# The values of the first sample, groups 5 to 8, moved ahead of the first running sums of branch A

## The chip, the core and the metric

The kernel runs on one core of a Trainium2 chip. Its engines are TensorE (PE, with its weight loads as PEld), VectorE (DVE), ScalarE (ACT), GpSimd (POOL) and SyncE (SP). Each takes its own instructions in the order in which the program gives them, and they meet only at semaphores. Transfers run on 16 DMA engines; POOL issues the gathers from the paged caches, SP most of the others. The metric is the device time of one execution in microseconds (us), median of several; lower is better.

## What is computed

One decoder layer runs for a prompt of 512 rows and for 8 samples of one row each. Attention has two branches; the place of this change is where branch A's prompt heads, branch A's samples and branch B's prompt heads are worked on together. Cut to that:

```
# branch A, prompt: 8 heads, strictly causal ("stick breaking")
z = q @ k.T * SCALE + bias                        # per head
later = reverse_cumsum(log_keep) - log_keep       # sums over later keys
a = exp(log_sigmoid(z) + later);  o = a @ v
# branch A, sample b of 8: the same over 4096 cached keys, 32 pages of 128
k_past = cache_k[page_table];  v_past = cache_v[page_table]
o = a @ v_past                                    # all 8 heads at once
# branch B, prompt: windowed softmax, three groups of 4 heads
p = softmax(q @ k.T * SCALE + slope * distance);  o = p @ v
# then: gates, branch outputs, w_o, residual, routed experts, final norm
```

## The kernel before

The program is a list of stages (prepare, project, attend, merge, route, experts, finish), each a block in which every engine has its own list. The change lies in attend, in PE's list. That list is written out by hand, and its order is the order of the work; the seven other samples and heads go through a loop over h from 1 to 7.

In attend, h counts two things at once: a head of the prompt in branch A, and a sample. For the prompt head, `score(h)` writes q.k to PSUM (`at_zp`); DVE's `first(h)` scales it out to SBUF (line 884), DVE and ACT make the softplus from it, line 896 being the last step; `sums(h)` multiplies that by triangles of ones into the same PSUM tile (line 746); DVE's `less(h)` takes the sums off (line 901). `score(h + 1)` writes the tile that `less(h)` reads, so it waits for it. `out` makes the head's output. The same softplus buffer serves every head.

For the sample, `values(h, g)` with g from 0 to 7 multiplies the weights `at_w` of sample h by one group of cached values, 4 pages or 1 MB, summing all eight groups into one PSUM tile `at_vp` (line 773). `columns(h)` turns the finished sum into a column. The groups come through `ring`, five slots of 1 MB. POOL gathers group n into slot n mod 5 as soon as the group five earlier has been multiplied (line 205, `ring_used`), and `values` waits until its group has landed (`ring_in`). The first five groups of sample 0 (g from 0 to 4) are gathered in the stage before; the sixth to the eighth (g 5, 6, 7) can be asked for only when slots come free in attend. Then follow the groups of sample 1, in the same ring.

For branch B, `score_b(n, g)` makes a group's scores (line 792), and `turn` and `mix` are the later steps. SP moves the samples' old keys and values of branch B to the outputs in pieces (`shift`), in attend one for each sample, and waits for all groups of the sample before (`used_all`).

Of the kernel before, what the change touches and what calls it, by code (L numbers as in the profile page):

```python
# [46 lines left out]
GROUPS_K = PAGES // GP  # L47
# [146 lines left out]
def column(g, r):  # L194

    return (GROUPS_K - 1 - g) * ROWS_K + (ROWS_K - 1 - r)
# [417 lines left out]
def attend(k):  # L614
# [26 lines left out]
    def pieces(qb):  # L641

        out, at = [], 0
        for g in range(NG):
            lo = FIRST[g](qb)
            out.append((lo, at, (qb + 1 - lo) * P))
            at += out[-1][2]
        return out

    def width(qb):  # L650
        return sum(w for _, _, w in pieces(qb))

    def blocks_of(qb):
        return [(g, lo + n) for g, (lo, _, w) in enumerate(pieces(qb)) for n in range(w // P)]
# [7 lines left out]
    with ExitStack() as ctx:  # L662
# [30 lines left out]
        def b_rows(slot, g, tile):  # L693
            return k.qk[slot % 2 * HD:(slot % 2 + 1) * HD, tile + 2 * g + slot // 2, :]
# [6 lines left out]
        with nc.Block() as block:  # L701
# [27 lines left out]
            def _(pe):  # L729
                def score(h):  # L730
                    if h >= 1:
                        pe.wait_ge(s["less"], h)
                    for kb in range(NB):
                        n = SEQ - kb * P
                        last = pe.matmul(zp[:, OFF[kb]:OFF[kb] + n], qk_rows(h, 1)[:, kb * P:(kb + 1) * P],
                                         qk_rows(h, 0)[:, kb * P:SEQ], start=True, stop=True)
                    last.then_inc(s["scored"], 1)

                def sums(h):
                    pe.wait_ge(s["soft"], h + 1)  # L740
                    if h >= 2:
                        pe.wait_ge(s["y_kept"], h - 1)
                    for kb in range(NB):
                        for kb2 in range(kb, NB):
                            n, at = SEQ - kb2 * P, OFF[kb] + (kb2 - kb) * P
                            last = pe.matmul(zp[:, at:at + n], k.const("later_eq" if kb2 == kb else "ones"),  # L746
                                             soft[:, OFF[kb2]:OFF[kb2] + n], start=(kb2 == kb),
                                             stop=(kb2 == NB - 1), skip_group_check=True)
                    last.then_inc(s["summed"], 1)
# [15 lines left out]
                def values(h, g):  # L765
                    n = N_GROUPS + h * GROUPS_K + g
                    if g == 0:
                        pe.wait_ge(s["w_laid"], h + 1)
                        if h >= 1:
                            pe.wait_ge(s["col_kept"], h)  # L770
                    pe.wait_ge(k.ring_in[n % RING], 16 * (n // RING + 1))
                    for r in range(ROWS_K):
                        last = pe.matmul(vp[r * PAD:(r + 1) * PAD, :], wt[:, h % 2, column(g, r), :],  # L773
                                         k.ring[:, n % RING, r * WA:(r + 1) * WA], start=(g == 0),
                                         stop=(g == GROUPS_K - 1))
                    last.then_inc(k.ring_used[n % RING], 1)
# [8 lines left out]
                def score_b(n, g):  # L785
                    j, qb = PAIRS[n]
                    lo, _, w = pieces(qb)[g]
                    if n or g:
                        pe.wait_ge(s["biased"], n * NG + g)
                    for i in range(2):  # L790
                        slot = 2 * j + i
                        last = pe.matmul(sps[:, i, 0:w], b_rows(slot, g, Q_TILE)[:, qb * P:(qb + 1) * P],
                                         b_rows(slot, g, K_TILE)[:, lo * P:lo * P + w], start=True, stop=True)
                    last.then_inc(s["b_scored"], 1)
# [41 lines left out]
                values(0, 2)  # L836
                values(0, 3)
                score_b(0, 2)
                sums(0)
                values(0, 4)  # L840
                values(0, 5)
                score(1)
                values(0, 6)
                values(0, 7)
                for h in range(1, HA):
                    sums(h)
                    columns(h - 1)
# [25 lines left out]
                n = HA - 1  # L873
# [7 lines left out]
            def _(dve):  # L881
# [29 lines left out]
                def bias(n, g):  # L911
                    j, qb = PAIRS[n]
                    _, at, w = pieces(qb)[g]
                    if n == 0 and g == 0:
                        dve.wait_ge(tables_in, 16)
                    if n >= 2 and g == 0:
                        dve.wait_ge(s["turned"], lots_before[n - 1])
                    dve.wait_ge(s["b_scored"], n * NG + g + 1)
                    for i in range(2):
                        c = g * SLOTS_B + 2 * j + i  # L920
                        last = dve.scalar_tensor_tensor(sc[:, n % 2, i, at:at + w], rel[:, g, SEQ - w:SEQ],
                                                        k.const("slope")[:, c:c + 1], sps[:, i, 0:w], ALU.mult,
                                                        ALU.add)
                    last.then_inc(s["biased"], 1)
# [1114 lines left out]
```

## Time and profile before

| | |
|---|---|
| median of 3 runs | 1336.58 us (1331.49 to 1340.64) |
| the profiled execution | 1337.21 us, of which the span from first to last instruction is 1335.3 us |
| PE busy | 1124.9 us (84% of the span) |
| DVE, ACT, POOL busy | 585.5, 246.1, 278.9 us |
| mean granted TensorE clock | 0.936 of full speed |
| mean DMA rate | 341 GB/s |

All times within the execution are counted from the start of the span. Attend's first matmul starts at 385.68 us. "Idle before" is the time an engine stood still ahead of a row, and the arrow names what ended it. A busy PE need not be a PE at its peak. The clock is a share of full speed: 1.00 stands for 2.4 GHz and 0.50 for 1.2 GHz. DMA share is the mean busy share of the 16 DMA engines. The time from issue to landing of a transfer counts from the start of the issuing instruction.

### The profile page before, as it was taken

The page shows a single profiled execution, that of the slowest core. Times are in us where ns is not written, and L with a number is a line of the kernel's source. Part 1 is how long each engine was busy: PE and PEld are TensorE (multiplying, and loading weights), DVE is VectorE, ACT ScalarE, POOL GpSimd, SP SyncE. Part 2 cuts the span into 40 slices and gives each one's busy share as a digit, 9 for nine tenths or more (in the row PEclk, how much of TensorE's full clock was granted, in tenths as well). Part 3 has the DMA queues.
Part 4 walks back from the last instruction along what each step waited for, and adds up shares of the span by engine and source line. Part 5 has one row for each costly group of instructions (what it writes and reads, how often), then busy time and mean ns, then how long its engine had stood idle before and what let it go on. Part 6 is the DMA issues. An engine that isn't in the chain of part 4 may idle for free. (4 is left out here: it accounts for less than half of the span.)

```text
span 1335.3 us, 13696 instructions
## 1 busy us (share of the span) xinstructions
PE 1124.9 (84%) x5474; PEld 662.4 (50%) x5474; DVE 585.5 (44%) x738; ACT 246.1 (18%) x399; POOL 278.9 (21%) x205
## 2 busy tenths in 40 slices
PE   3999999999987999979999629988887878877770
PEld 2877888888854454436555313333333333333330
DVE  3089999999965647425521341111111111111115
ACT  2022111210324535420021101111111111111112
POOL 1035454545312323300000001111111111111110
PEclk9999999999988999989999759999989999899995
DMA  6969999999837999989783398999999999999935
GB/s 192 378 231 387 372 389 381 403 400 410 310 142 266 361 424 410 406 339 345 221 256 106 149 410 329 402 410 407 405 404 405 410 402 409 404 404 406 406 154 207
DMA packets 104342, 455.71 MB, mean 341 GB/s; under 512 B 13613, under 2 KB 45661, under 8 KB 57445
## 3 DMA queue, kind: packets, MB, share of 16 engines
q1 hardware_dynamic: 72469, 301.43, 58.3%
q0 software_dynamic: 24176, 144.13, 27.6%
q10 hardware_dynamic: 7632, 9.25, 2.0%
q8 instruction: 45, 0.74, 0.2%
q14 instruction: 20, 0.16, 0.0%
HBM read 442.10 MB, written 65.44 MB: 380 GB/s over the span
## 5 line engine op out<-in xcount | busy, mean ns | idle before, releaser
L505 PE MATMUL proj_ps<-hT,w_slots 128*128 128x260 f32 x1472 | 330.9, 385 | 3.3 <-PEq L305 2.4
L1836 PE MATMUL ex_gp<-raw,ex_xT 128*64 128x512 f32 x1024 | 257.8, 651 | 81.3 <-DMA raw<-in_w_up_e 78.9
L505 PEld LDWEIGHTS proj_ps<-hT,w_slots 128*128 128x128 f32 x1472 | 278.6, 191 | 53.7 <-issue 10.3
L1836 PEld LDWEIGHTS ex_gp<-raw,ex_xT 128*64 128x64 f32 x1024 | 85.1, 148 | 230.2 <-issue 225.8
L205 POOL DMA_INDIRECT ring<-in_cache_k_a,run_sb x64 | 140.7, 2199 | 192.9 <-DVE scores L573 164.0
L1788 DVE TENSOR_TENSOR ex_hm<-ex_sg,ex_gp 64x512 f32<-64x512 f32 x32 | 21.7, 679 | 355.5 <-ACT ex_sg L1767 355.5
L566 DVE TENSOR_TENSOR ring<-ring,q_rep 128x2048 f32<-128x2048 f32 x64 | 145.9, 2282 | 42.2 <-ACT q_rep L550 41.1
L573 DVE TENSOR_REDUCE scores<-ring 128x32 f32<-128x2048 f32 x64 | 145.8, 2280 | 0.0
L1738 POOL DMA_INDIRECT pair_rows<-ex_yg,ex_to x32 | 29.6, 925 | 419.3 <-PE ex_xp L1822 415.8
L1851 PE MATMUL ex_yp<-raw,ex_hmT 128*64 128x512 f32 x512 | 116.0, 592 | 0.5 <-DVE ex_hmT L1803 0.5
L205 POOL DMA_INDIRECT ring<-in_cache_v_a,run_sb x64 | 72.6, 1134 | 166.5 <-PE at_vp L773 148.0
L1767 ACT ACTIVATE ex_sg<-ex_gp 64x512 f32<-64x512 f32 x32 | 19.0, 594 | 334.6 <-PE ex_gp L1836 334.6
L773 PE MATMUL at_vp<-ring,at_w 128*32 128x512 f32 x512 | 68.9, 626 | 11.9 <-DMA ring<-in_cache_v_a,run_sb 11.9
L1851 PEld LDWEIGHTS ex_yp<-raw,ex_hmT 128*64 128x64 f32 x512 | 42.3, 137 | 67.5 <-issue 66.9
L1161 PE MATMUL mg_ps<-mg_wo,mg_mix 128*128 128x512 f32 (+1 forms) x160 | 71.2, 600 | 0.2 <-DVE mg_mix L1328 0.2
L1795 DVE COPY ex_yg<-ex_yp 64x512 f32<-64x512 f32 x32 | 21.9, 683 | 67.8 <-PE ex_yp L1851 67.8
L1822 PEld LDWEIGHTS ex_xp<-consts_sb,ex_xg 64*128 64x128 f32 x264 | 31.6, 200 | 38.1 <-issue 38.1
L746 PE MATMUL at_zp<-at_soft,consts_sb 128*128 128x128 f32 (+3 forms) x160 | 38.9, 400 | 9.0 <-DVE at_soft L896 8.0
L1161 PEld LDWEIGHTS mg_ps<-mg_wo,mg_mix 128*128 128x128 f32 (+1 forms) x160 | 27.0, 173 | 39.3 <-issue 39.2
L1822 PE MATMUL ex_xp<-consts_sb,ex_xg 64*128 64x64 f32 x264 | 36.1, 278 | 11.9 <-DMA ex_xg<-h_rows,ex_from 11.9
L1719 POOL DMA_DIRECT2D ex_opened<-in_g_final x2 | 1.1, 569 | 209.3 <-POOLq L1479 209.3
L528 ACT ACTIVATE stage<-proj_ps 128x520 f32<-128x520 f32 x26 | 15.7, 604 | 155.0 <-PE proj_ps L505 154.6
(257 smaller groups left out, 985.9 us busy)
## 6 DMA issues: line engine op xcount, KB each, us to landing
raw<-in_w_gate_e SPq DMA_DIRECT2D x64, 1024.0 KB, 29.1
raw<-in_w_up_e SPq DMA_DIRECT2D x64, 1024.0 KB, 29.1
raw<-in_w_down_e SPq DMA_DIRECT2D x64, 1024.0 KB, 29.5
o_kvs<-in_cache_kv_b SPq DMA_DIRECT2D x39, 1024.0 KB
w_slots<-in_w_in SPq DMA_DIRECT2D x23, 1024.0 KB, 13.6
qk<-in_cache_kv_b ACTq DMA_DIRECT2D x36, 128.0 KB, 3.1
gate_rows<-stage ACTq DMA_DIRECT2D x16, 260.0 KB, 7.1
mg_wo<-in_w_o SPq DMA_DIRECT2D x1, 4096.0 KB, 25.1
```

Of the source, the lines that this page charges most:

```text
L205: pool.indirect_dma_start(k.ring[:, n % RING, :], None, runs, bass.IndirectOffsetOnAxis(ap=k.run[:, i:i + 1], axis=0), bounds_check=runs.s ...
L505: last = pe.matmul(pp[:, j, half, 0:H], w[:, m % W_PARTS, c, j * P:(j + 1) * P], k.hT[:, c, half * H:(half + 1) * H], start=(c == 0), stop ...
L566: dve.tensor_tensor(v, v, qrep[:, n // GROUPS_K, :].unsqueeze(1).to_broadcast([P, ROWS_K, WA]), ALU.mult).then_inc(multiplied, 1)
L573: dve.tensor_reduce(k.scores[:, b, :, at:at + ROWS_K].rearrange("p h r -> p r h")[:, ::-1], k.ring[:, n % RING, :].rearrange("p (r h d) -> ...
L746: last = pe.matmul(zp[:, at:at + n], k.const("later_eq" if kb2 == kb else "ones"), soft[:, OFF[kb2]:OFF[kb2] + n], start=(kb2 == kb), stop ...
L773: last = pe.matmul(vp[r * PAD:(r + 1) * PAD, :], wt[:, h % 2, column(g, r), :], k.ring[:, n % RING, r * WA:(r + 1) * WA], start=(g == 0), ...
L1161: last = pe.matmul(ps[0:r, n % 2, :], mixT[:, c, b * P:b * P + r], wo[:, c, h * 512:(h + 1) * 512], start=(c == 0), stop=(c == KC - 1))
L1738: pool.indirect_dma_start(k.io["pairs"], bass.IndirectOffsetOnAxis(ap=to_row[:, j, :], axis=0), yg[:, j, :], None, bounds_check=2 * TOK - ...
L1795: dve.tensor_copy(yg[:, j, 0:512], yp[0:SLOT, j]).then_inc(s["y_kept"], 1)
L1822: last = pe.transpose(xp[:, c, :], v[:, c, :], k.const("ident", SLOT)[:, 0:SLOT])
L1836: last = pe.matmul(gp[at:at + SLOT, j], xT[:, c, :], raw[:, slot, c1 * FF:(c1 + 1) * FF], start=(c == 0), stop=(c == KC - 1))
L1851: last = pe.matmul(yp[h * SLOT:(h + 1) * SLOT, j], hmT[:, c, :], raw[:, slot, o:o + 512], start=(c == 0), stop=(c == FC - 1))
```

## The change

Ahead of the loop, `values(0, 4)` to `values(0, 7)` stood in two pairs, one after `sums(0)` and one after `score(1)`. Now all four stand ahead of `sums(0)`. Nothing else in the text differs, and no other engine's list changes; the numbers of later lines fall by two.

```diff
                 values(0, 3)
                 score_b(0, 2)
+                for n in range(4, GROUPS_K):
+                    values(0, n)
                 sums(0)
-                values(0, 4)
-                values(0, 5)
                 score(1)
-                values(0, 6)
-                values(0, 7)
                 for h in range(1, HA):
                     sums(h)
```

In PE's list, ahead of `sums(0)`, the difference reads as follows (`at_vp` is the tile of `values`, `at_sp` that of `score_b`, `at_zp` that of `score` and `sums`; `ring_in3` and so on are the landings in the slots, `at_soft` the finished softplus):

```order
 L792 MATMUL at_sp<-qk 128x512 [waits at_biased]
 L792 MATMUL at_sp<-qk 128x512
+L773 MATMUL at_vp<-ring,at_w 32x512 [waits ring_in3]
+L773 MATMUL at_vp<-ring,at_w 32x512 x3
+L773 MATMUL at_vp<-ring,at_w 32x512 [waits ring_in4]
+L773 MATMUL at_vp<-ring,at_w 32x512 x3
+L773 MATMUL at_vp<-ring,at_w 32x512 [waits ring_in0]
+L773 MATMUL at_vp<-ring,at_w 32x512 x3
+L773 MATMUL at_vp<-ring,at_w 32x512 [waits ring_in1]
+L773 MATMUL at_vp<-ring,at_w 32x512 x3
 L746 MATMUL at_zp<-at_soft,consts_sb 128x512 [waits at_soft]
 L746 MATMUL at_zp<-at_soft,consts_sb 128x384
```

Four groups, each with a wait for a landing, now stand between the last branch B score of the first head and the first sums.

Still in PE's list, between `sums(0)` and `sums(1)`, where the four groups stood (`at_less` is DVE's end of `less(0)`):

```order
-L773 MATMUL at_vp<-ring,at_w 32x512 [waits ring_in3]
-L773 MATMUL at_vp<-ring,at_w 32x512 x3
-L773 MATMUL at_vp<-ring,at_w 32x512 [waits ring_in4]
-L773 MATMUL at_vp<-ring,at_w 32x512 x3
 L735 MATMUL at_zp<-qk 128x512 [waits at_less]
 L735 MATMUL at_zp<-qk 128x384
 L735 MATMUL at_zp<-qk 128x256
 L735 MATMUL at_zp<-qk 128x128
-L773 MATMUL at_vp<-ring,at_w 32x512 [waits ring_in0]
-L773 MATMUL at_vp<-ring,at_w 32x512 x3
-L773 MATMUL at_vp<-ring,at_w 32x512 [waits ring_in1]
-L773 MATMUL at_vp<-ring,at_w 32x512 x3
```

The second scores now follow the first sums with nothing between them, and the second sums follow the second scores with nothing between them.

## Rows read from the trace of the kernel before

**Rows 1.** The page, slices of the span: PE in tenths, then DMA share.
```profile
PE   3999999999987999979999629988887878877770
...
DMA  6969999999837999989783398999999999999935
```

**Rows 2.** Windows (us): busy time and count by engine, clock, DMA share, GB/s.
```profile
400.00:405.00 5.00, 5.00 (x35) 2.89 (x33) 4.61 (x5) 2.06 (x3) 0.00 (x0) 1.00 1.00 401
420.00:425.00 5.00, 5.00 (x36) 3.81 (x34) 1.86 (x3) 0.78 (x2) 0.00 (x0) 0.93 0.09 39
480.00:500.00 20.00, 19.37 (x141) 10.18 (x134) 9.03 (x20) 9.72 (x15) 7.28 (x8) 1.00 1.01 422
620.00:640.00 20.00, 20.00 (x72) 13.11 (x72) 12.34 (x24) 0.00 (x0) 0.00 (x0) 1.00 0.91 313
```

**Rows 3.** Timeline of PE: start, length, operation, [idle before it <- what ended it].
```profile
396.53 1.13 PE L792 MATMUL at_sp<-qk 64*128 64x512 f32 x4
398.59 4.60 PE L746 MATMUL at_zp<-at_soft,consts_sb 128*128 128x512 f32 x20 [0.93 <-DVE at_soft L896]
403.12 1.92 PE L773 MATMUL at_vp<-ring,at_w 128*32 128x512 f32 x16
404.98 2.42 PE L735 MATMUL at_zp<-qk 64*128 64x512 f32 x8
...
416.33 6.73 PE L746 MATMUL at_zp<-at_soft,consts_sb 128*128 128x512 f32 x20 [7.08 <-DVE at_soft L896]
```

**Rows 4.** Timeline of DVE, same columns.
```profile
403.23 1.49 DVE L901 TENSOR_TENSOR at_z<-at_z,at_zp 128x1280 f32<-128x1280 f32 x1 [0.32 <-PE at_zp L746]
...
407.44 1.55 DVE L884 TENSOR_SCALAR at_z<-at_zp,b_sb_sb 128x1280 f32<-128x1280 f32 x1 [1.79 <-PE at_zp L735]
...
415.38 0.90 DVE L896 TENSOR_TENSOR at_soft<-at_soft,consts_sb 128x128 f32<-128x128 f32 x4
```

**Rows 5.** Timeline of POOL, the issues of the value gathers, same columns.
```profile
392.99 0.99 POOL L205 DMA_INDIRECT ring<-in_cache_v_a,run_sb  x1 [37.18 <-PE at_vp L773]
394.54 0.99 POOL L205 DMA_INDIRECT ring<-in_cache_v_a,run_sb  x1 [0.56 <-issue]
396.56 1.91 POOL L205 DMA_INDIRECT ring<-in_cache_v_a,run_sb  x1 [1.03 <-PE at_vp L773]
398.77 0.99 POOL L205 DMA_INDIRECT ring<-in_cache_v_a,run_sb  x1 [0.30 <-issue]
405.01 1.10 POOL L205 DMA_INDIRECT ring<-in_cache_v_a,run_sb  x1 [5.25 <-PE at_vp L773]
...
426.17 0.99 POOL L205 DMA_INDIRECT ring<-in_cache_v_a,run_sb  x1 [14.16 <-PE at_vp L773]
```

**Rows 6.** Landings: issues at 392.99, 394.54, 396.56, then all of the ring.
```profile
DMA to landing us min/median/max: 5.6/5.6/5.6
...
DMA to landing us min/median/max: 6.8/6.8/6.8
...
DMA to landing us min/median/max: 7.7/7.7/7.7
...
DMA to landing us min/median/max: 5.5/9.7/17.3
```

**Rows 7.** Windows of 1 us around two falls of the clock.
```profile
413.00:414.00 1.00, 0.00 (x0) 0.00 (x0) 0.14 (x1) 0.98 (x2) 0.00 (x0) 0.93 0.87 352
...
420.00:421.00 1.00, 1.00 (x5) 0.83 (x4) 0.00 (x0) 0.00 (x0) 0.00 (x0) 0.66 0.39 164
577.00:578.00 1.00, 0.85 (x8) 0.16 (x8) 0.00 (x0) 0.00 (x0) 0.00 (x0) 0.85 1.02 418
581.00:582.00 1.00, 1.00 (x9) 0.45 (x8) 0.17 (x1) 0.86 (x4) 0.00 (x0) 0.95 1.00 410
```

**Rows 8.** Timeline of PE, its waits for gathers near the end.
```profile
573.44 1.07 PE L773 MATMUL at_vp<-ring,at_w 128*32 128x512 f32 x8 [1.11 <-DMA ring<-in_cache_v_a,run_sb]
577.14 1.46 PE L773 MATMUL at_vp<-ring,at_w 128*32 128x512 f32 x8 [2.64 <-DMA ring<-in_cache_v_a,run_sb]
```

## The prediction

> **What bounds the kernel now.** I read the slices of the page first, for what fills each part. PE is busy nearly throughout up to the middle of the span, with the DMA engines low at the twelfth slice and again from the 21st to the 23rd, and then, in the experts, the DMA engines stand at 8 or 9 tenths up to the 38th [rows 1]. The windows then show what bounds the stage of the change. In the thick of attend (480 to 500 us) DMA share is 1.01 and PE is busy 19.37 of 20 us: both are full. But at 420 to 425 us the DMA engines moved 39 GB/s at a share of 0.09, while PE was busy [rows 2]. So there is a point early in attend at which every gather that could be asked for has landed, and that point splits the stage in two. What lies behind it starts from a full ring and repeats as it is, only earlier or later. After attend PE is full (20.00 of 20 us at 620) [rows 2], and in the experts the DMA engines are [rows 1]. All of that is started by attend's end, so a shift of attend's end shifts the end of the kernel.
>
> Next I read the timeline of PE from 396 us, to see what decides when the second half begins. `sums(0)` starts at 398.59 after 0.93 us of idle, ended by DVE's line 896, the softplus. Two groups of values take 403.12 to 404.98, `score(1)` starts there, then two more groups, and then PE stands still for 7.08 us, again until line 896, and `sums(1)` starts at 416.33 [rows 3]. That is a chain: `sums(0)`, DVE's `less(0)` at 403.23, `score(1)`, DVE's `first(1)` at 407.44 right behind the end of `score(1)`, ACT's softplus, line 896 from 415.38 for 0.90 us, `sums(1)` [rows 3, 4]. The four groups of values are inside this chain only as filling: PE had no other work. POOL in turn waits 14.16 us, until 426.17, for PE to free a slot, which `values(1, 0)` behind `sums(1)` does [rows 5]. So both halves of the machine, PE and the gathers, start again from `sums(1)`. Whatever moves `sums(1)` moves everything behind it.
>
> **The change part by part.** (1) PE now runs `values(0, 4)` to `values(0, 7)` ahead of `sums(0)`. The last branch B score starts at 396.53 and takes 1.13, so PE is free at 397.66 [rows 3]. Two groups take 1.86 us (403.12 to 404.98), one 0.93 [rows 3]. Group 4 was gathered long before. Were all four there, they would end at 397.66 + 4 x 0.93 = 401.4, and `sums(0)` would slip by 2.8 us from 398.59.
>
> (2) They are not all there. POOL asks for groups 5, 6 and 7 at 392.99, 394.54 and 396.56, when `values(0, 0)` to `values(0, 2)` have freed their slots [rows 5], and nothing ahead of that point moves. They take 5.6, 6.8 and 7.7 us from issue to landing [rows 6]: they land at 398.6, 401.3 and 404.3. In the old order nobody noticed, since group 5 was wanted at about 404 and group 7 only behind `score(1)`, which ends at 407.4 [rows 3]. In the new order PE does group 4 until 398.6 and group 5 until 399.6, waits 1.7 us, does group 6 until 402.3, waits 2.0 us, and does group 7 from 404.3 to 405.2. The softplus that `sums(0)` needs has been ready since 398.5. So `sums(0)` starts at 405.2 instead of 398.59, **6.6 us later**. What hides this? Nothing: queued behind the waiting matmuls on PE is `sums(0)`, and for it wait DVE's `less(0)`, `score(1)` and the whole chain above.
>
> (3) What is given back: between the sums and `score(1)` two groups are gone. Before, `score(1)` came 404.98 - 398.59 = 6.39 us after the start of `sums(0)`. Now it waits for `less(0)` alone, which starts 4.64 us after the start of `sums(0)` and takes 1.49 [rows 3, 4]; with 0.05 us from DVE's end to PE (416.28 to 416.33), that is 6.18. **The credit is 0.2 us.** The two groups behind `score(1)` lay in the 7.08 us wait and give nothing back; the wait grows to about 8.9 us.
>
> (4) The gathers for sample 1 are asked for earlier. The first of these that the change moves was issued at 405.01; now its slot is free at 398.6, and POOL, which has another issue from 398.77 for 0.99 us and 0.30 us between two issues, comes to it at 400.06 [rows 5], 5.0 us earlier. The others move by about as much, and so does SP's piece of `shift`, which waits for all of sample 0. I cost this at nothing: the ring holds five groups, all of them landed by 420 to 425 us already before the change [rows 2], and the first slot comes free behind `sums(1)`, now later. The hole in the transfers only gets longer.
>
> On the DMA engines, full at 480 to 500 us, there is a rule that speaks for this change. The Trainium skill, Perfetto Trace Analysis, Optimization Strategy, says to take the most contended resource, find the gaps on it, find the semaphore it waits for and make that come sooner; here that would be `ring_used`, and it does come sooner. By the rule the sum would be 5.0 us less than before; by the rows of (4) it is nothing, and the rule is weighed again as the first rival.
>
> (5) The clock of PE. Before, it fell in the 7.08 us wait (0.93 at 413 to 414) and rose only within `sums(1)` (0.66 at 420 to 421) [rows 7], and those sums took 6.73 us where `sums(0)` took 4.60 [rows 3]: 2.13 us. In the new order that wait is longer and this loss stays, or at best goes (-2.1, were `sums(1)` to run at full speed). New are the two waits ahead of `sums(0)`, 1.7 and 2.0 us with one group between. The nearest rows are two such waits near the end of attend, 1.11 and 2.64 us with one group between [rows 8]: there the clock fell (0.85 at 577 to 578) and was back at 581 to 582 (0.95) [rows 7]. From these shares it fell at 577.7 and rose at 581.1, 3.4 us at half speed, 1.7 us lost. If the clock instead held, the term is 0; if it fell for all of `sums(0)`, it is 2.1 us. I take 1.7, because the waits there add up to 3.75 us and here to 3.7.
>
> **The sum**: 6.6 - 0.2 + 1.7 = +8.1 us, with ends at +6.6 - 0.2 - 2.1 = +4.3 and +6.6 - 0.2 + 2.1 = +8.5. On the profiled execution's own 1337.21 us that is 1345.3. That execution lies 0.6 us above the median of the three runs, 1336.58, so for the median I forecast 1344.7, rounded to **1344.5 us**, or 0.6% slower.
>
> **The rivals.** *The gathers bound the stage and gain.* Place: POOL's issues from 405.01 on. If attend's length were set by transfers alone, an issue 5.0 us earlier would end it 5.0 us earlier: 1331.6 us. For it speaks the DMA share of 1.01 at 480 us, against it the share of 0.09 at 420 us and POOL's 14.16 us wait for PE. It is what the page's rule on the most contended resource would give. It decides if `sums(1)` is not later than before, that is, if groups 5 to 7 cost PE no wait and the four groups lie elsewhere than in front of the softplus. Chance 0.10.
>
> *The loads are there.* The landing of a gather may be earlier than these rows show, as none but one value is known for each. Without the waits only (1) and (3) are left: 2.8 - 0.2 = +2.6, 1339.2 us. It also stands for the case that the change hardly does what it says. Against it: 5.5 us is the shortest landing of all gathers [rows 6], and group 7 cannot be asked for earlier than its slot is free. Chance 0.08.
>
> *The landing is late, and the loss is over 1%.* The gathers' landings range from 5.5 to 17.3 us with a median of 9.7 [rows 6]. Now that POOL asks for sample 1's groups while group 7 is still under way, they share the 16 engines. Were group 7 to take 17.3 us, `sums(0)` would be 9.6 us later still: 1354.1. Over 1% (13.4 us) begins where it takes 13.0 us instead of 7.7. Against it: the later gathers are queued behind it, and at 400 to 405 us the engines were at a share of 1.00 already before the change [rows 2] and group 7 landed in 7.7 us. Chance 0.06.
>
> **How the numbers follow.** The forecast (groups wait, `sums(0)` slips by 5 to 8 us, all behind it shifts) has a chance of 0.76. About 1% is what a measurement of this kernel can tell from no change: the three runs lie between 1331.49 and 1340.64, 0.7% apart. The range reaches from 1337 to 1352 us: the forecast's +4.3 to +8.5 with half the spread of the runs (4.6 us) on either side would be 1336.3 to 1349.7; I leave the lowest 0.7 us out, since the loss of the clock in `sums(1)` hardly goes, and add 2 us above for a landing somewhat later than 7.7. That holds the loads-are-there case too and leaves out the gain and most of the late landing. Faster by over 1% asks for 13 us, which no case gives: 0.02. Slower by over 1%: most of the late landing and a twentieth of the forecast by spread, 0.09. Within 1%: 0.89.
>
> **What would show it.** In the profile after, PE has waits ended by DMA ahead of two of the four groups, and `sums(0)` starts near 405 us; `score(1)` follows `less(0)` with no values between; PE's wait ahead of `sums(1)` is about 9 us; the hole in the transfers is some 6 us longer; from `sums(1)` on all rows stand 6 to 9 us later, to the end. The steps are wrong if `sums(0)` starts before 402, if group 7 lands after 407, or if the shift seen at `sums(1)` shrinks on the way to attend's end. The prediction is wrong if PE or the gathers catch up behind `sums(1)`, by a slack that I don't see.

## The result, and the profile after

The changed kernel takes 1347.69 us (median of 9 runs, 1344.17 to 1351.51) against 1336.58 for the kernel before (9 runs too): ratio 1.0081, with a 95% interval of 1.0064 to 1.0099, that is 8.6 to 13.2 us more. The profiled execution took 1351.51 us, the slowest of the nine, with a span of 1349.7; I therefore read the loss stage by stage, and not from the two spans.

The timeline of PE in the changed kernel answers to [rows 3]. Its first row is attend's first matmul, which stood at 385.68 us before; line numbers above the loop are unchanged.

```profile
386.15 4.29 PE L735 MATMUL at_zp<-qk 64*128 64x512 f32 x7 [3.23 <-PEq L425]
...
398.06 1.07 PE L773 MATMUL at_vp<-ring,at_w 128*32 128x512 f32 x8
399.91 1.06 PE L773 MATMUL at_vp<-ring,at_w 128*32 128x512 f32 x8 [0.79 <-DMA ring<-in_cache_v_a,run_sb]
403.58 1.93 PE L773 MATMUL at_vp<-ring,at_w 128*32 128x512 f32 x8 [2.61 <-DMA ring<-in_cache_v_a,run_sb]
406.06 1.94 PE L773 MATMUL at_vp<-ring,at_w 128*32 128x512 f32 x8 [0.55 <-DMA ring<-in_cache_v_a,run_sb]
407.93 5.69 PE L746 MATMUL at_zp<-at_soft,consts_sb 128*128 128x512 f32 x20
415.20 2.91 PE L735 MATMUL at_zp<-qk 64*128 64x512 f32 x8 [1.58 <-DVE at_z L899]
427.04 6.37 PE L746 MATMUL at_zp<-at_soft,consts_sb 128*128 128x512 f32 x20 [8.94 <-DVE at_soft L894]
```

After the four `values` groups (398.06 to 406.06) come `sums(0)`, `score(1)`, `sums(1)`. Three of the groups waited for their gathers: 0.79, 2.61 and 0.55 us. Counted from attend's first matmul, to take out where the stage begins, `sums(0)` starts at 21.78 us against 12.91 before (+8.87), `score(1)` at 29.05 against 19.30 (+9.75) and `sums(1)` at 40.89 against 30.65 (+10.24). The wait ahead of `sums(1)` grew from 7.08 to 8.94 us. The last two groups of values and the first 2.2 us of `sums(0)` ran at half speed, as the windows below show.

POOL's issues answer to [rows 5], same columns: the gather of group 7, the first of sample 1's that comes earlier, and the one that waits for `values(1, 0)`.

```profile
397.03 0.99 POOL L205 DMA_INDIRECT ring<-in_cache_v_a,run_sb  x1 [0.62 <-issue]
...
399.94 0.99 POOL L205 DMA_INDIRECT ring<-in_cache_v_a,run_sb  x1 [0.47 <-issue]
...
436.51 0.99 POOL L205 DMA_INDIRECT ring<-in_cache_v_a,run_sb  x1 [26.70 <-PE at_vp L773]
```

The first is at 10.88 us from attend's first matmul, exactly as before (396.56 - 385.68). The second is at 13.79 us where its counterpart (405.01) was at 19.33, 5.5 us earlier; 5.0 was worked out. And it bought nothing that these rows show: POOL's wait for `values(1, 0)` grew from 14.16 to 26.70 us. The landings of groups 5, 6 and 7, in the order of [rows 6]:

```profile
DMA to landing us min/median/max: 5.7/5.7/5.7
DMA to landing us min/median/max: 8.1/8.1/8.1
DMA to landing us min/median/max: 9.0/9.0/9.0
```

Group 7 took 9.0 us where the profile before had shown 7.7. The windows of the changed kernel (columns as in rows 2) show the clock and the hole in the transfers:

```profile
403.00:404.00 1.00, 0.42 (x4) 0.20 (x8) 0.88 (x2) 0.06 (x1) 0.00 (x0) 0.67 1.01 401
410.00:411.00 1.00, 1.00 (x5) 0.68 (x4) 0.00 (x0) 0.00 (x0) 0.00 (x0) 0.92 1.06 434
416.00:417.00 1.00, 1.00 (x4) 0.56 (x3) 0.08 (x1) 0.89 (x1) 0.00 (x0) 0.99 0.95 401
...
430.00:431.00 1.00, 1.00 (x5) 0.70 (x4) 0.00 (x0) 0.00 (x0) 0.00 (x0) 0.68 0.00 0
420.00:425.00 5.00, 0.00 (x0) 0.00 (x0) 0.99 (x2) 4.36 (x4) 0.00 (x0) 0.50 0.02 7
```

The third and the second figure from the end of the last row, a clock of 0.50 and a DMA share of 0.02, say that from 420 to 425 us both PE's clock and the transfers were down. From the other shares, the clock was at half speed from 403.3 to 410.2 and again from 417.0 to 430.6.

Behind `sums(1)` everything is later by about the same. The timeline of PE in the kernel before, `sums(2)`, `sums(7)` and merge's first matmul:

```profile
445.05 4.60 PE L746 MATMUL at_zp<-at_soft,consts_sb 128*128 128x512 f32 x20
...
563.02 4.60 PE L746 MATMUL at_zp<-at_soft,consts_sb 128*128 128x512 f32 x20
...
599.98 6.22 PE L1143 MATMUL mg_ps<-oT,qk 128*128 128x260 f32 x16 [0.63 <-PEq L701]
```

and in the changed kernel:

```profile
455.39 4.60 PE L746 MATMUL at_zp<-at_soft,consts_sb 128*128 128x512 f32 x20
...
574.54 4.60 PE L746 MATMUL at_zp<-at_soft,consts_sb 128*128 128x512 f32 x20
...
611.00 5.70 PE L1141 MATMUL mg_ps<-oT,qk 128*128 128x260 f32 x16 [0.63 <-PEq L701]
```

That is +10.3, +11.5 and +11.0 us, or +9.9, +11.1 and +10.6 from attend's first matmul.

### The profile page after: what moved, and what is told of

Read it like the earlier page. It is cut to its first block and busy times, and to the rows that moved or that the text cites. A ratio compares the mean times of both kernels' runs of the same rounds, so it can differ in the third digit from the quotient of the medians.

```text
span 1349.7 us, 13696 instructions
## 1 busy us (share of the span) xinstructions
PE 1140.9 (85%) x5474; PEld 667.9 (49%) x5474; DVE 585.5 (43%) x738; ACT 246.0 (18%) x399; POOL 274.9 (20%) x205
## 5 line engine op out<-in xcount | busy, mean ns | idle before, releaser
L1834 PE MATMUL ex_gp<-raw,ex_xT 128*64 128x512 f32 x1024 | 265.4, 668 | 73.8 <-DMA raw<-in_w_up_e 72.0
## 6 DMA issues: line engine op xcount, KB each, us to landing
w_slots<-in_w_in SPq DMA_DIRECT2D x23, 1024.0 KB, 12.5
mg_wo<-in_w_o SPq DMA_DIRECT2D x1, 4096.0 KB, 25.5
```

The costliest lines, as they stand in the source:

```text
L1834: last = pe.matmul(gp[at:at + SLOT, j], xT[:, c, :], raw[:, slot, c1 * FF:(c1 + 1) * FF], start=(c == 0), stop=(c == KC - 1))
```

## The experiments

Times are medians of several runs, except that before_again and after_again are one run each. "Second sums" is the start of `sums(1)`, counted from attend's first matmul, in the one profiled execution of each.

| kernel | ratio to before (95%) | us against before | second sums, us |
|---|---|---|---|
| before | | | 30.65 |
| before_again | | one run | 30.87 |
| changed | 1.0081 (1.0064 to 1.0099) | +11.1 | 40.89 |
| after_again | | one run | 41.03 |
| e1_one | 1.0000 (0.9984 to 1.0017) | 0 | 30.53 |
| e2_three | 1.0054 (1.0032 to 1.0075) | +7.2 | 37.65 |
| e3_wait | 1.0083 (1.0055 to 1.0111) | +11.1 | 40.24 |
| e4_work | 1.0014 (0.9998 to 1.0030) | +1.9 | 33.02 |
| e5_held | 1.0066 (1.0041 to 1.0092) | +8.8 | 40.82 |
| e6_warm | 1.0078 (1.0050 to 1.0106) | +10.4 | 42.03 |
| e7_fill | 0.9978 (0.9956 to 1.0001) | -2.9 | 32.41 |
| e8_fill3 | 0.9966 (0.9950 to 0.9982) | -4.6 | 30.45 |
| e8_again | 0.9957 (0.9937 to 0.9977) | -5.8 | 31.41 |

Theory "landing": PE waits, in front of the first sums, for groups 5 to 7 to land. Rivals: "work", the groups' own multiplications in front of the sums, and "gathers", the earlier gathers of sample 1 crowding the rest.

**e1_one**, one group ahead.

```diff
                 score_b(0, 2)
+                values(0, 4)
                 sums(0)
-                values(0, 4)
                 values(0, 5)
```

> Only group 4 (landed in the stage before) moves ahead of the first sums; groups 5 to 7 stay where they were. Theory 'landing' (the loss is PE waiting for groups 5 to 7 to land, in front of the sums): the group fits into the 0.93 us for which PE waited there anyway, so 0 us (-1 to +1) against before. Rival 'work' (the loss is the work of the groups ahead of the sums, each alike): a quarter of 11 us, +2.8. Rival 'gathers' (the loss is that sample 1's gathers are issued earlier and crowd group 7 and each other): one gather of four moves, about +2.

No difference, and PE's timeline says why:

```profile
383.25 3.83 PE L735 MATMUL at_zp<-qk 64*128 64x512 f32 x7 [3.23 <-PEq L425]
...
396.24 4.60 PE L746 MATMUL at_zp<-at_soft,consts_sb 128*128 128x512 f32 x20
...
413.78 6.66 PE L746 MATMUL at_zp<-at_soft,consts_sb 128*128 128x512 f32 x20 [7.08 <-DVE at_soft L896]
```

The group went into the wait that was there: `sums(0)` starts at 12.99 us from attend's first matmul, against 12.91 before. One quarter of the work costs nothing, against "work" (+2.8). The time, 0 us (-2.1 to 2.3), doesn't exclude the 2 us of "gathers".

**e2_three**, three groups ahead.

```diff
                 score_b(0, 2)
+                values(0, 4)
+                values(0, 5)
+                values(0, 6)
                 sums(0)
-                values(0, 4)
-                values(0, 5)
                 score(1)
-                values(0, 6)
                 values(0, 7)
```

> Groups 4, 5 and 6 ahead of the sums, group 7 behind the second scores. Landing: the sums wait for group 6 instead of group 7, which lands 2.5 to 3 us earlier; the sums start at 402 to 404.5, +4 to +7 against before in the end, the clock's part included. Work: three quarters of 11, +8. Gathers: three of four moved, +8.

Measured +7.2 us (4.3 to 10.0), just above what "landing" gave; "work" and "gathers" (+8) fit as well. The timeline of PE shows the place:

```profile
383.22 3.82 PE L735 MATMUL at_zp<-qk 64*128 64x512 f32 x7 [3.23 <-PEq L425]
...
400.35 1.47 PE L773 MATMUL at_vp<-ring,at_w 128*32 128x512 f32 x8 [2.91 <-DMA ring<-in_cache_v_a,run_sb]
401.75 5.85 PE L746 MATMUL at_zp<-at_soft,consts_sb 128*128 128x512 f32 x20
...
420.87 6.52 PE L746 MATMUL at_zp<-at_soft,consts_sb 128*128 128x512 f32 x20 [7.07 <-DVE at_soft L896]
```

The wait is for group 6, 2.91 us, and the sums start right behind it, 5.6 us later than before.

**e3_wait**, the wait without the move.

```diff
                 score_b(0, 2)
+                n = N_GROUPS + GROUPS_K - 1
+                pe.wait_ge(k.ring_in[n % RING], 16 * (n // RING + 1))
                 sums(0)
```

> The order of before, with one wait added on PE ahead of the first sums, for the landing of group 7; no work moves, and sample 1's gathers come later than in the changed kernel, not earlier. Landing: sums at 404 to 406, +6 to +7.5, and the clock falls in the wait, another 1 to 2: +7 to +10. Work: 0, as no work stands ahead of the sums. Gathers: 0, as none is issued earlier.

+11.1 us (7.4 to 14.9): as much as the whole change, with no group moved and no gather issued earlier. Both rivals had 0; the landing theory had +7 to +10.

```profile
382.01 3.00 PE L735 MATMUL at_zp<-qk 64*128 64x512 f32 x7 [3.23 <-PEq L425]
...
401.78 7.32 PE L746 MATMUL at_zp<-at_soft,consts_sb 128*128 128x512 f32 x20 [7.85 <-DMA ring<-in_cache_v_a,run_sb]
...
422.25 7.33 PE L746 MATMUL at_zp<-at_soft,consts_sb 128*128 128x512 f32 x20 [7.08 <-DVE at_soft L898]
```

One of its windows within the first sums:

```profile
406.00:407.00 1.00, 1.00 (x4) 0.70 (x4) 0.00 (x0) 0.00 (x0) 0.00 (x0) 0.50 0.00 0
```

In PE's timeline the sums wait 7.85 us for the gather of group 7 and start 6.9 us later than before; they then run in 7.32 us instead of 4.60, since the clock is at half speed up to 407.3 (0.84 in the window from 407 to 408). 6.9 + 2.7 = 9.6 us is the whole delay of the second sums (40.24 - 30.65). The parts are not those of the changed kernel, where `sums(0)` slips by 8.87, as group 7 has still to be multiplied, and runs only 1.09 us longer.

**e4_work**, the work without the wait: group 4 is multiplied four times, so the first sample's sum is not the reference's.

```diff
+                def values(h, g, times=1):
...
-                    for r in range(ROWS_K):
+                    for r in list(range(ROWS_K)) * times:
...
                 score_b(0, 2)
+                values(0, 4, times=4)
                 sums(0)
-                values(0, 4)
-                values(0, 5)
                 score(1)
+                values(0, 5)
```

> Group 4 is multiplied four times ahead of the sums (it counts four times in the first sample's sum), groups 5 to 7 follow behind the second scores: the changed kernel's work in front of the sums without a wait for a landing. Landing: sums slip by 2.8, credit 0.2: +2.6 (2 to 3.5), no fall of the clock ahead of the sums. Work: +11. Gathers: 0 to +1, sample 1's gathers move little.

+1.9 us (-0.3 to 4.0). The second sums are 2.4 us late, of which the sums' own slip is 2.6 (15.48 against 12.91), in PE's timeline:

```profile
383.45 3.82 PE L735 MATMUL at_zp<-qk 64*128 64x512 f32 x7 [3.23 <-PEq L425]
...
395.36 3.64 PE L773 MATMUL at_vp<-ring,at_w 128*32 128x512 f32 x32
398.93 4.60 PE L746 MATMUL at_zp<-at_soft,consts_sb 128*128 128x512 f32 x20
...
416.47 7.11 PE L746 MATMUL at_zp<-at_soft,consts_sb 128*128 128x512 f32 x20 [6.23 <-DVE at_soft L896]
```

The groups run back to back into `sums(0)`, at full speed. So the work is worth what was worked out for it; the rest is the wait and, in it, the clock.

**e5_held**, the changed kernel with sample 1's gathers held back.

```diff
                 for n in range(N_GROUPS + RING, 2 * N_GROUPS):
+                    if n == N_GROUPS + GROUPS_K:
+                        pool.wait_ge(k.ring_in[(n - 1) % RING], 16 * ((n - 1) // RING + 1))
                     load_group(k, pool, "cache_v_a", n)
```

> The changed kernel, but POOL issues sample 1's gathers only when group 7 has landed. Landing: groups 5 to 7 land as in the changed kernel, within 0.5 us of 5.7, 8.1 and 9.0 us from issue, the ring is full again long before sample 1 is wanted, and the time is the changed kernel's, +10 to +12 against before. Gathers: group 7 lands about 1.3 us earlier after its issue (7.7 us, as before the change) or more, and 1.5 us or more of the loss are back.

+8.8 us (5.5 to 12.3). The time alone doesn't exclude that 1.5 us came back. The trace decides: POOL's timeline has the issue of group 7 and the held one behind it:

```profile
394.64 0.99 POOL L205 DMA_INDIRECT ring<-in_cache_v_a,run_sb  x1 [0.69 <-issue]
404.38 0.99 POOL L205 DMA_INDIRECT ring<-in_cache_v_a,run_sb  x1 [8.75 <-DMA ring<-in_cache_v_a,run_sb]
```

The DMA view gives the landing of group 7:

```profile
DMA to landing us min/median/max: 9.0/9.0/9.0
```

9.0 us, as in the changed kernel, with nothing of sample 1 under way; and the second sums come at 40.82 against 40.89. Up to there the earlier gathers neither help nor harm.

**e6_warm**, small matmuls in PE's waits.

```diff
+                def warm(times):
+                    for _ in range(times):
+                        pe.matmul(op[:, 0:SEQ // 2], k.const("ident"), k.qk[:, 0, 0:SEQ // 2], start=True, stop=True)
+
-                for n in range(4, GROUPS_K):
-                    values(0, n)
+                values(0, 4)
+                warm(1)
+                values(0, 5)
+                warm(5)
+                values(0, 6)
+                warm(3)
+                values(0, 7)
                 sums(0)
```

> The changed kernel with nine small matmuls (128 x 256, identity, into a PSUM tile that is overwritten later) in PE's waits for groups 5, 6 and 7, so that PE is not idle there. Landing with its clock term: the sums start where they do in the changed kernel or up to 1 us earlier, run at full speed (4.6 instead of 5.7 us), as do the second scores: 1.5 to 2.5 us of the loss come back, +8.5 to +9.5 against before. If the clock plays no part: +11, or more by the matmuls that overrun.

+10.4 us (6.7 to 14.2): nothing that can be told from the changed kernel. PE's timeline:

```profile
384.50 4.39 PE L735 MATMUL at_zp<-qk 64*128 64x512 f32 x7 [3.23 <-PEq L425]
...
406.47 1.06 PE L773 MATMUL at_vp<-ring,at_w 128*32 128x512 f32 x8 [1.31 <-DMA ring<-in_cache_v_a,run_sb]
407.46 4.60 PE L746 MATMUL at_zp<-at_soft,consts_sb 128*128 128x512 f32 x20
413.64 3.95 PE L735 MATMUL at_zp<-qk 64*128 64x512 f32 x8 [1.58 <-DVE at_z L908]
426.53 7.01 PE L746 MATMUL at_zp<-at_soft,consts_sb 128*128 128x512 f32 x20 [8.94 <-DVE at_soft L903]
```

The window in which the clock falls:

```profile
414.00:415.00 1.00, 1.00 (x3) 0.35 (x2) 0.52 (x3) 0.45 (x1) 0.00 (x0) 0.69 1.01 426
```

`sums(0)` did run at full speed, 4.60 instead of 5.69 us. But then `score(1)` took 3.95 instead of 2.91 and `sums(1)` 7.01 instead of 6.37: the clock fell later instead, at 414.4, within `score(1)`. From the start of `sums(0)` to the end of `sums(1)` it is 26.1 us here and 25.5 in the changed kernel. The expectation failed; in this one profile the clock's loss in the chain is not got back by filling the first waits alone. That the second sums stand at 42.03 us and not near 41 has another cause: the clock was at half speed from 383.7 to 393.9 us here, and from 386.5 to 393.4 in the kernel before, and group 7 was asked for at 12.10 us from attend's first matmul instead of 10.88.

**e7_fill** and **e8_fill3**, versions that fill the waits of the kernel before with work that is ready. The second one's PE list, up to the loop, and its other moves:

```diff
                 score_b(0, 2)
+                values(0, 4)
                 sums(0)
-                values(0, 4)
                 values(0, 5)
                 score(1)
                 values(0, 6)
                 values(0, 7)
+                columns(0)
+                score_b(1, 0)
+                values(1, 0)
+                values(1, 1)
+                values(1, 2)
                 for h in range(1, HA):
...
                 first(1)
+                own(0)
+                dve.wait_ge(s["col_made"], 1)
+                dve.tensor_copy(k.oT[:, 0:WA // P, SEQ], vp[:, 0:WA // P]).then_inc(s["col_kept"], 1)
                 softplus(1)
...
                 exp_a(0)
-                softplus(1)
                 weights(1)
+                softplus(1)
```

The same steps are left out of the loop's turn with h = 1. e7_fill has no `values(1, 2)` there, and ACT makes the copy, behind `softplus(1)`.

> A version that fills both waits of the kernel before with work that is ready: group 4 in the 0.93 us ahead of the first sums, group 5 ahead of the second scores; and in the 7 us ahead of the second sums, behind groups 6 and 7: the column of sample 0, the first branch B score of the second head and groups 0 and 1 of sample 1 (with the work for them on DVE and ACT moved forward). By the landing theory all that starts the second sums is as before, 3.4 us of PE's work leave the stretch behind it, and the second sums run at full speed (2.1 us): -5.5, and -3 to -7 with the gathers' part. If the stretch behind is bound by transfers alone: the gathers start again at 416 instead of 426 us, at most -7. If it isn't a matter of either: 0.

-2.9 us (-5.9 to 0.1), less than forecast and just not clear of no change. PE's timeline, with its second sums and merge's first matmul:

```profile
384.54 4.39 PE L735 MATMUL at_zp<-qk 64*128 64x512 f32 x7 [3.23 <-PEq L425]
...
398.80 4.60 PE L746 MATMUL at_zp<-at_soft,consts_sb 128*128 128x512 f32 x20
...
414.00 3.02 PE L773 MATMUL at_vp<-ring,at_w 128*32 128x512 f32 x16 [1.80 <-issue]
416.95 5.15 PE L746 MATMUL at_zp<-at_soft,consts_sb 128*128 128x512 f32 x20
...
594.90 3.75 PE L1154 MATMUL mg_ps<-oT,qk 128*128 128x260 f32 x16 [0.63 <-PEq L701]
```

The two groups of sample 1 came only when ACT had made the copy (413.74 to 413.90) and took 3.02 us, while the clock fell. They kept the sums back by at most 0.7 us, as DVE's last softplus step ended at 416.29. The larger part of the 1.8 us by which the second sums are late is older: the first sums already stand at 14.26 us instead of 12.91, behind a longer stretch at half speed at attend's start, as in e6_warm. Even so attend took 210.4 us from its first matmul to merge's in this execution, against 214.3 before.

> The filling version with two more moves: DVE, not ACT, copies sample 0's column out (DVE stands still there), so that sample 1's values can start some 2 us earlier, and three of its groups instead of two stand ahead of the second sums. By the landing theory the second sums start no later than before, counted from attend's first matmul (30.6 us), PE doesn't stand still long enough ahead of them for the clock to fall, and 4.5 us of PE's work leave the stretch behind: -6 (-4 to -8) against before, 1 to 3 us better than the first filling version. If group 2 of sample 1 lands late (over 11 us from its issue), the second sums wait for it and the gain shrinks to the first version's or below: -2 to 0.

-4.6 us (-6.7 to -2.4), as forecast: faster than both kernels, by a third of one per cent than the kernel before. At the second sums, PE's timeline:

```profile
383.49 3.76 PE L735 MATMUL at_zp<-qk 64*128 64x512 f32 x7 [3.23 <-PEq L425]
...
412.74 1.06 PE L773 MATMUL at_vp<-ring,at_w 128*32 128x512 f32 x8 [1.09 <-DMA ring<-in_cache_v_a,run_sb]
413.94 4.60 PE L746 MATMUL at_zp<-at_soft,consts_sb 128*128 128x512 f32 x20
```

Three groups of sample 1 are done, the last after 1.09 us of waiting, the second sums come at 30.45 us and run at full speed. But in this execution attend took 214.6 us from its first matmul to merge's, against 214.3 before: what was ahead at the third sums was lost by the eighth. So I ran it once more, and both kernels too, for second profiles.

> The second filling version once more: its time was 0.34% lower, but in its one profile attend was as long as before (214.6 us against 214.3), since what was gained by the third sums was lost again on the way to the eighth. If the gain lies in attend, attend is 208 to 212 us long here and the ratio 0.994 to 0.999; if the first profile was typical, attend is 214 to 216 us and the ratio near 1.

-5.8 us (-8.4 to -3.1): the gain holds. Its place isn't shown: attend took 214.7 us again, so neither of the two cases came as expected. The full speed of the second sums didn't come again either: the third group of sample 1 kept PE waiting for 2.30 us, and the sums started at 31.41 us and took 6.29.

> The kernel before once more, for a second profile. If the landing of group 7 varies between executions (as 9.0 to 9.8 us in the kernels that issue it alike suggests against 7.7 in the first profile), it is anywhere from 7.5 to 10 us here, and attend's length from its first matmul to merge's is 214 us within 2, since nobody waits for group 7 in this order. If 7.7 belongs to this order, it is 7.7 again within 0.3.

One run, 1339.74 us. PE's timeline has attend's first and merge's first matmul:

```profile
384.18 3.97 PE L735 MATMUL at_zp<-qk 64*128 64x512 f32 x7 [3.23 <-PEq L425]
...
601.16 6.37 PE L1143 MATMUL mg_ps<-oT,qk 128*128 128x260 f32 x16 [0.63 <-PEq L701]
```

The DMA view gives the landing of group 7, which POOL issued at 395.06:

```profile
DMA to landing us min/median/max: 11.0/11.0/11.0
```

11.0 us, and attend took 217.0 us, not 214.3: both lie outside what was expected. The 2.7 us arose behind the third sums, which stand at 59.28 us against 59.37. So 7.7 was one draw, and so was 214.3; against the mean of the two, 215.6, the gain of e8 in attend is about 1 us of its 5, and the rest stays open.

> The changed kernel once more, for a second profile: the second sums 39 to 43 us after attend's first matmul, with group 7's landing of 9 to 10 us from issue and the clock falling somewhere between the values and the second sums; attend 224 to 227 us long.

One run, 1345.71 us; the second sums at 41.03 us, group 7 in 9.1 us, attend 224.1 us. It repeats the first profile, and attend's loss is 224.48 - 215.64 = 8.8 us over two executions each. Of the 11.1 us by time the other 2.3 are not located; two executions of one kernel differ by as much.

## Why the prediction held, point by point

The forecast was 1344.5 us, +8.1 before rounding; measured were +11.1 (8.6 to 13.2), inside the range, on the slower side and short of 1%. It lies beyond the upper end of the sum itself (+8.5). What held it in the range is the half spread of the runs (4.6 us), an allowance for noise and not for a term of the wrong size; the 2 us for a later landing were not needed.

(1) The work of the four groups: worked out as 2.8 us of slip if all had landed. e4 shows 2.6 at the first sums. Right.

(2) The wait for groups 5 to 7: right in place and cause, as e3 shows by itself, and mis-sized. The term was 6.6 us, with two waits of 3.7 us together; `sums(0)` slipped by 8.87, behind three waits of 3.95. Of the difference, 1.3 us is the landing of group 7 (9.0 instead of 7.7), and 0.94 is group 7's own multiplication at half speed (1.87 us from 406.06 to 407.93, instead of 0.93), which belongs to the clock.

(3) The credit of 0.2: right. From the start of `sums(0)` to `score(1)` it is 7.27 us, of which 1.09 is the slower `sums(0)`; the rest, 6.18, is the figure worked out.

(4) The earlier gathers, costed at nothing: right. They came 5.5 us earlier, POOL waited 12.5 us longer, and e5 takes them away without a change at the second sums. The page Perfetto Trace Analysis of the Trainium skill, Optimization Strategy, has one find the semaphore that the engine one optimizes for waits on, and make it come sooner; taken for the transfers, it did come sooner here, and no trace shows a gain from it, since PE and not the transfers decided when the ring moved on. The hole in the transfers grew by more than the 6 us expected: the DMA share is down from 420.4 to 427.7 us before and from 419.2 to 438.2 after, some 12 us longer. It begins 1.2 us earlier and ends 10.5 us later, with the second sums; the shift of 8.1 us that the prediction worked out is itself more than 6.

(5) The clock, taken at 1.7 us: measured 0.94 in group 7, 1.09 in `sums(0)`, 0.49 in `score(1)` (2.91 against 2.42) and -0.36 in `sums(1)` (6.37 against 6.73), 2.2 us together. The size was near, the picture not: the fall lasted 6.8 us, twice what I had taken, a second one followed, and in e6's profile filling the first waits only moved it.

The terms as measured: 8.87 - 0.94 - 0.2 + 2.16 = +9.9 us, which is what `sums(2)` shows. The forecast of a rigid shift behind `sums(1)` holds up to the third sums: +9.9 in the first two profiles, +10.1 in the second two (69.39 against 59.28). From there on the pairs disagree: at `sums(7)` and at merge the first has +11.1 and +10.6, the second +7.6 and +7.1. A shift that shrinks on the way was among the signs that the steps are wrong; two pairs don't settle it. The other signs didn't come: `sums(0)` started at 407.93, group 7 landed at 406.0. The rows behind `sums(1)` stood 9.9 us and more later in the first pair, and not 6 to 9.

The rivals: the gain fell (the second sums are later); "the loads are there" fell by the three waits; the late landing came in part, 9.0 and 9.1 us in the changed kernel instead of 7.7, not the 13.0 from which it would have decided.

## What to carry to other kernels

Work that "has to be done anyway" is free only where its inputs have arrived; in front of a chain that sets the pace, on an engine that takes its list in order, a wait for a transfer costs all that it is longer than the wait it replaces, and e3 shows that the wait alone does it: 7.85 us in place of 0.93 made 6.9, and the clock's fall in it 2.7 more. Put into each wait only what is ready by then: one group fitted into 0.93 us at no cost, four cost 11 us. And a landing that nobody waited for is known from one draw: read its spread from other gathers or a second profile before a sum rests on it.

## What the runs showed of the hardware

The same gather, issued 10.83 to 10.88 us after attend's first matmul in eleven traces, took from 7.7 to 11.0 us to land, whether or not other gathers were issued behind it; 7.7, the one that the prediction rested on, was the shortest. It took 8.9 to 9.1 us in the five executions whose first sums stood behind a wait for group 6 or 7 (both of the changed kernel, e2, e3 and e5), and 10.0 to 11.0 in five of the six whose first sums didn't (before_again, e1, e4 and both of e8), the sixth being the 7.7. Why is open.

The clock of PE fell after very different histories. In the kernel before, it fell in a wait of 7.08 us [rows 3, 7]. In e6_warm it fell at 414.4 us, when PE was busy with `score(1)`, after idle times of 1.31 us (up to 406.47) and 1.58 us (up to 413.64). In the changed kernel it was at half speed from 417.0, within `score(1)`, to 430.6 us, 3.6 us of `sums(1)` included.
